# Feed-forward of a hybrid layer: down blocks that wait for thirds of the last product, and a final norm placed between a tile's adds

### What does this kernel compute?

```
def rms_norm(x, g):
    xf = x.astype(jnp.float32)
    y = xf * lax.rsqrt(jnp.mean(xf * xf, axis=-1, keepdims=True) + NORM_EPS)
    return (y * g.astype(jnp.float32)).astype(x.dtype)
...
    h2 = rms_norm(x, norm_ffn)
    gate, up = jnp.split(h2 @ w_ffn_in, 2, axis=-1)
    x = x + (jax.nn.silu(gate) * up) @ w_ffn_out
...
    y_prompt = rms_norm(xp, norm_final)
    y_sample = rms_norm(xs, norm_final)
```

### What was edited?

On TensorE, one wait for all products of a group is replaced by three: tiles 0 to 2 wait for all but the last two products, tiles 3 to 5 for all but the last, tiles 6 to 8 for all. On VectorE the final norm of tile f moves from behind the fourth add of tile f+1 to behind its first add. For the last tile (8), VectorE multiplies the first half by gamma as soon as its adds are done, and ScalarE multiplies that half by the reciprocal root afterwards; the second half is scaled on VectorE as before. The store of the first half of tile 8 waits for both halves.

```
@@ block.sync @@
-                    sp.wait_ge(s_fy, i + 1)
+                    sp.wait_ge(s_fy, min(i + 1 + (i == 16), 18))
@@ block.tensor @@
                     pe.wait_ge(s_w2, 4 * FIRST[gi + 1])
-                    pe.wait_ge(s_act, n)
                     if gi in (1, 2, 3, 4):
                         pe.wait_ge(s_sd, 8 * gi)
                     for ri in range(NR):
+                        if ri % 3 == 0:
+                            pe.wait_ge(s_act, n - 2 + ri // 3)
@@ block.vector @@
+                def final_norm(f):
+                    if f == 8:
+                        v.wait_ge(s_gam, 48)
+                        v.wait_ge(s_yo[0], 16 * 4)
+                        v.wait_ge(s_dx, 36 * 6 - 2)
+                        v.tensor_tensor(out=yo[0][:], in0=xn[:, 8, 0:1024], in1=gam[:, 0:1024], op=ALU.mult)
+                    v.wait_ge(s_fq, 4 * f + 4)
+                    v.tensor_reduce(out=small[:, 8:9], in_=ssq[:, f % 2, :], axis=mybir.AxisListType.X, op=ALU.add
+                                    ).then_inc(s_fm, 1)
+                    v.wait_ge(s_fs, f + 1)
+                    v.reciprocal(out=small[:, 11:12], in_=small[:, 10:11]).then_inc(s_fr, 1)
+                    v.wait_ge(s_fr, f + 1)
+                    v.wait_ge(s_gam, 48)
+                    for hf in range(f == 8, 2):
+                        i = 2 * f + hf
+                        H = slice(hf * 1024, (hf + 1) * 1024)
+                        if i >= 4:
+                            v.wait_ge(s_yo[i % 4], 16 * (i // 4))
+                        v.scalar_tensor_tensor(out=yo[i % 4][:], in0=xn[:, f, H], scalar=small[:, 11:12],
+                                               in1=gam[:, H], op0=ALU.mult, op1=ALU.mult).then_inc(s_fy, 1)
...
-                    for ri in range(NR + (gi == 5)):
-                        for cb in range(4 if ri < NR else 0):
+                    for ri in range(NR):
+                        for cb in range(4):
...
                             add(m, 0, ri, cb, s_dn, s_dx, 4 + cb)
                             m += 1
-                        if gi == 5 and ri:
-                            f = ri - 1
...
+                            if gi == 5 and cb == 0 and ri:
+                                final_norm(ri - 1)
+                final_norm(8)
@@ block.scalar @@
                     a.activation(out=small[:, 10:11], in_=small[:, 8:9], func=AF.Sqrt, scale=1.0 / D,
                                  bias=small[:, 12:13]).then_inc(s_fs, 1)
+                a.wait_ge(s_fr, 9)
+                a.activation(out=yo[0][:], in_=yo[0][:], func=AF.Copy, scale=small[:, 11:12]).then_inc(s_fy, 1)
```

### Where does the old version spend its time?

How to read it: one execution, slowest core, us unless ns; L and a number is a source line. 1 busy time by engine, 2 the same in 40 slices (tenths; PEclk the granted TensorE clock), 3 DMA queues, 4 the chain that set the end, 5 groups by cost and what they waited for, 6 DMA issues and landing times.

```text
span 2009.7 us, 32396 instructions; the slowest of 8 cores (2004.5 to 2009.7 us)
## 1 busy us (share of the span) xinstructions
PE 1839.9 (92%) x12056; PEld 1007.6 (50%) x12056; DVE 846.0 (42%) x1566; ACT 461.5 (23%) x1090; POOL 291.5 (15%) x293
## 2 busy tenths in 40 slices
PE   1999376989999998899999999999999999999997
PEld 1656243445454554445545545554555455546653
DVE  6688885873455555125151122113211311231127
ACT  3654622323344444013100000000000000000024
POOL 3002101000333422010102200210121012101000
PEclk9999588999999999899999999999999999999999
DMA  9752329793745845771749853993598289809604
GB/s 219 218 155 72 68 69 161 163 217 128 96 58 62 108 82 114 184 81 20 103 48 138 116 67 48 135 119 36 83 128 105 21 111 120 105 1 126 63 22 168
DMA packets 308282, 207.88 MB, mean 103 GB/s; under 512 B 203040, under 2 KB 279200, under 8 KB 304416
## 3 DMA queue, kind: packets, MB, share of 16 engines
q0 software_dynamic: 263200, 111.16, 47.3%
q1 hardware_dynamic: 44928, 94.65, 15.5%
HBM read 289.12 MB, written 27.82 MB: 158 GB/s over the span
## 4 chain that ended last, share of the span: by engine, by line
PE 58%; ACT 0%; issue 0%; DVE 0%; DVEq 0%; ACTq 0%
PE ps L1528 34%; PE ps L1552 17%; PE ps L1505 6%; PE ps L270 0%; PE ps L1541 0%; DVE actT L1593 0%; ACT sil L1643 0%; ACT sqs L1649 0%; DVEq L1450 0%; ACT mixT L302 0%; ACT small L1656 0%; DVE small L1616 0%; DVE small L1619 0%; DVEq L1592 0%; ACTq L1642 0%
## 5 line engine op out<-in xcount | busy, mean ns | idle before, releaser
L1528 PE MATMUL ps<-mixT,wgu 128*128 128x384 bf16 x4224 | 689.0, 326 | 1.5 <-ACT mixT L302 1.3
L1528 PEld LDWEIGHTS ps<-mixT,wgu 128*128 128x128 bf16 x4224 | 413.1, 98 | 275.9 <-issue 1.8
L1552 PE MATMUL ps<-w,actT 128*128 128x512 bf16 x1584 | 342.8, 379 | 9.6 <-DVE actT L1593 9.6
L1593 DVE TENSOR_TENSOR actT<-sil,ps 128x384 bf16<-128x384 f32 x132 | 73.1, 554 | 598.3 <-ACT sil L1643 598.3
L1562 DVE TENSOR_TENSOR xn<-xn,ps 128x512 f32<-128x512 f32 x252 | 171.8, 686 | 261.1 <-PE ps L1552 177.1
L1643 ACT ACTIVATE sil<-ps 128x384 f32<-128x384 f32 x132 | 64.8, 491 | 908.3 <-PE ps L1528 908.3
L1552 PEld LDWEIGHTS ps<-w,actT 128*128 128x128 bf16 x1584 | 154.6, 98 | 197.2 <-issue 11.8
L1479 POOL DMA_DIRECT2D wgu<-w_f x88 | 101.0, 1153 | 596.7 <-PE ps L1528 533.2
L417 PE MATMUL ps<-ring,wblk 128*128 128x384 bf16 (+1 forms) x768 | 127.1, 325 | 16.6 <-ACT ring L573 12.6
L1199 PE MATMUL ps<-wqg,hTo 128*128 128x512 bf16 x576 | 137.4, 382 | 0.0
L513 PE MATMUL ps<-xw,hTx 128*128 128x512 bf16 x512 | 121.1, 392 | 17.8 <-DMA xw<-w_in 13.9
(11 more groups left out here) (227 smaller groups left out, 1651.4 us busy)
## 6 DMA issues: line engine op xcount, KB each, us to landing
wgu<-w_f POOLq DMA_DIRECT2D x88, 512.0 KB, 9.7
w<-w_f POOLq DMA_DIRECT2D x11, 2048.0 KB, 17.6
xa<-xs SPq DMA_DIRECT2D x17, 1024.0 KB, 8.2
hTx<-hT_d SPq DMA_DIRECT2D x32, 512.0 KB, 6.8
xw<-w_in POOLq DMA_DIRECT2D x20, 512.0 KB, 11.9
xn<-xs SPq DMA_DIRECT2D x9, 1024.0 KB, 10.6
y<-yo SPq DMA_DIRECT2D x18, 512.0 KB, 2.7
hT_d<-ring SPq DMA_DIRECT2D x17, 512.0 KB, 9.0
```

The costliest lines, as they stand in the source:

```text
L1528: ins = pe.matmul(ps[pb + x][:, 0:cn], wgu[fc % 3][:, k, x, :], h2T[:, k, c0:c0 + cn], start=(k == 0), stop=(k == 15))
L1552: ins = pe.matmul(ps[4 + cb][:], actT[k][:, ri * 128:(ri + 1) * 128], w2[k // 4][:, k % 4, cb * 512:(cb + 1) * 512], start=(k == 0), stop= ...
L1593: v.tensor_tensor(out=actT[fi][:, c0:c0 + cn], in0=sil[n % 2][:], in1=ps[(n % 2) * 2 + 1][:, 0:cn], op=ALU.mult).then_inc(s_act, 1)
```

### How long did it take before?

| | before |
|---|---|
| measured time, median of 3 | 2012.93 us |
| profiled execution, its own time | 2011.26 us |
| its span on the slowest core (core 7) | 2009.7 us |
| TensorE busy | 1839.9 us, 92% |
| VectorE busy | 846.0 us, 42% |
| ScalarE busy | 461.5 us, 23% |
| gate and up matmuls (L1528) | 689.0 us |
| down matmuls (L1552) | 342.8 us |
| adds to the residual (L1562) | 171.8 us |
| mean granted TensorE clock of core 7 | 0.972 |

### What was predicted before the run?

TensorE was taken to bound the feed-forward; 9.6 us from six waits plus 2.6 us from the tail made 12.2 us, giving 2000.7 us, range 1998.8 to 2004.0.

### What happened to the run time?

Faster: a run takes 0.53% less time than it did.

| | before | after |
|---|---|---|
| measured time, median of 4 | 2013.85 us (2012.18 to 2015.83) | 2002.76 us (2001.18 to 2006.42) |
| profiled execution, its own time | 2011.26 us | 2002.63 us |
| its span on the slowest core | 2009.7 us (core 7) | 2001.1 us (core 0) |
| spans of the eight cores | 2004.5 to 2009.7 us | 1987.0 to 2001.1 us |
| waits of the down line on the product, slowest core | 9.6 us in 6 | none |

The ratio is 0.9947, 95% interval 0.9935 to 0.996: the kernel is faster by 0.4 to 0.65%, some 11 us. Executions in which the cores of one die ran at a lower clock are left out of every range here.

A forecast was written before the change was run, and what follows sets the result against it.

The forecast's parts named there:

- the tail: From TensorE's last matmul to the span's end: earlier norms and side-by-side scaling, less the stores' give-back, save 2.6 us.
- the hand-overs: Gate and up to down, six times: TensorE's waits for the last third's silu and product go, saving 9.6 us.
- clock rival: TensorE's clock falls as gaps close; one 50 us stretch at half clock adds 25 us, about 2026 us; slower: chance 0.02.
- The tail's norms: After TensorE's end: tile 7's norm moves ahead of tile 8's last three adds, so ScalarE's squares finish 2.3 us earlier.
- tile 7's norm starts near 1993.7: VectorE in the tail: this norm starts after tile 8's first add and ends near 1997.2, three adds following to 1999.1.
- The split of the last scaling and the stores: Kernel's end: scaling tile 8's halves side by side saves 1.24 us; second store issue and shared transfer give back 0.9 us.
- The order on VectorE: Smaller miss in the tail: tile 8's adds and stores delayed, only the tail's gain lost, about 2003.3 us; no separate chance.

### Why was the prediction right, and which of its terms were not?

**The main cause.** Six times in the kernel before TensorE stood still between the last gate and up matmul of a group and the first down matmul, while ScalarE's silu and VectorE's product of the last third ran: 9.6 us of waits. The first three down tiles read only the first third of the products, so the wait could go. With the three waits by thirds put alone into the kernel before, the time from the first unbroken stretch of gate and up (a fixed point ahead of all that was changed) to TensorE's last matmul fell from 1035.53 to 1024.95 us on the median core, and the measured ratio was 0.994 against 0.9947 for the whole change. That is the gain; the tail is a tenth of it.

**The sum.** It was forecast as 9.6 us at the hand-overs and 2.6 us in the tail, 12.2 us; the traces give 10.6 and 1.2, 11.8 us, on the median core. The total came out near in part by luck: one term was 1.0 us too small and the other 1.4 us too large.

**The hand-overs, 9.6 forecast and 10.6 measured: right in mechanism, one part left out.** The forecast took the row of waits as the whole price. That row counts from the end of the record of the last gate and up matmul to the start of the first down matmul. In an unbroken stream the next matmul starts before that record ends: matmuls of 384 columns start every 46.80 / 288 = 0.163 us, and the record of one lasts 0.33 us. A stop costs the idle time and this overlap too. The two matmuls on either side of the second hand-over, first in the kernel before (core 7), then after the change (core 0):

```profile
1173.53 0.33 PE L1528 MATMUL ps<-mixT,wgu 128*128 128x384 bf16 x1
...
1175.52 0.38 PE L1552 MATMUL ps<-w,actT 128*128 128x512 bf16 x1 [1.66 <-DVE actT L1593]
```

```profile
1175.06 0.33 PE L1528 MATMUL ps<-mixT,wgu 128*128 128x384 bf16 x1
1175.22 0.38 PE L1553 MATMUL ps<-w,actT 128*128 128x512 bf16 x1
```

From start to start it is 1.99 us before and 0.16 us after, 1.83 us less, and the idle time is 1.66 of that. Six times 0.16 us is the missing 1 us. It isn't lost inside the down product: the chain gives that 62.32 us after a stall and 62.16 us without one only because it counts from a start in the one case and from the end of a record in the other. From its first start to the next gate and up it is 1237.67 - 1175.52 = 62.15 us before and 1237.38 - 1175.22 = 62.16 us after. The Trainium skill, page "TensorE: Matmul & The Clock Gate", section "Single matmul latency", gives (398 + N) / 2.4 ns at full clock for a single matmul of N columns, 326 ns for 384 and 379 ns for 512. The records here have the same means, but their ends are modelled; the differences of starts above stand without them.

**No clock rival.** Closing the gaps was named as a way to lose time if TensorE's clock fell. It did not: after the change every stretch of 100 us from 1000 to 1900 us of the slowest core is 100.00 us busy at granted clock 1.00.

**The tail's norms, forecast 2.3 us earlier at the last sum, measured 1.2.** The step that failed is "tile 7's norm starts near 1993.7", that is 4.3 us ahead of TensorE's end. It starts 3.2 us ahead of it. The forecast let VectorE keep up with TensorE. In fact VectorE falls behind at the very first of the final norms, where ScalarE loads a table before the root. The timeline after the change, core 0:

```profile
1937.75 0.15 DVE L1573 TENSOR_REDUCE small<-ssq 128x1 f32<-128x4 f32 x1
1937.97 1.28 ACT L1665 ACT_TABLE_LOAD   x1 [1.05 <-DVE small L1573]
...
1946.03 0.16 DVE L1573 TENSOR_REDUCE small<-ssq 128x1 f32<-128x4 f32 x1 [1.14 <-ACT sqs L1658]
```

From this first sum to the second pass 8.28 us, and TensorE takes 62.16 / 9 = 6.91 us for a tile. After that VectorE hardly gains on it. It does the norm of one tile (3.5 us), then four adds in one go (2.5 us), and then waits 0.86 us for ScalarE, which can square the last three blocks only after those adds: a loop of 6.84 us from sum to sum (1980.52 to 1987.36), and 7.20 us once. At TensorE's pace from the first sum on, tile 7's norm would have started at 1937.75 + 7 x 6.91 = 1986.1, 1.3 us earlier than the 1987.36 measured. That is an estimate: no run leaves the table load out. As it is, the norm of tile 7 still runs when TensorE has finished. The three last adds therefore start at TensorE's end + 0.3 us instead of 0.8 us before it, and the squares and the last sum follow 1.1 us later than forecast.

**The split of the last scaling and the stores, forecast +1.24 and -0.9 us, measured together 0.** The change scales the two halves of the last tile side by side on ScalarE and VectorE. With this undone in the changed kernel the scalings ended 1.2 us later and the core at the same distance from TensorE's end, 10.58 against 10.63 us. Before the change the store of the first half already ran while VectorE scaled the second. Both halves, 1.05 MB, move at about 400 GB/s in 2.6 us from the first store on, and that burst sets the end. It starts when the first half is ready, 5.9 us behind TensorE's end with both halves on VectorE, and when both are ready, 6.0 us behind it, with the split: the same moment. The prediction gave back 0.9 us of the split's 1.24 for shared transfer; all of it had to go. The Trainium skill, page "DMA: Bandwidth & Descriptors", section "Where 436 GB/s comes from", puts the ceiling of a core's SBUF ports at 435 GB/s and says that between HBM and SBUF the HBM side binds, at about 358 GB/s for a core. The 387 to 427 GB/s in the full slices of the last burst lie between the two, so here the second figure did not bind.

**The order on VectorE.** The forecast named a second way to miss: an order on VectorE that delays tile 8's adds and takes the tail's whole gain, which would leave about 2003.3 us. The adds were delayed, and 1.2 us of the tail's gain stayed.

**The time itself.** 2000.7 us was forecast and 2002.76 us measured, 2.1 us more. Of that 0.4 us is the sum's miss on the median core. Another 0.9 us is the start of the sum: it went from 2012.93 us, and with a fourth execution the median of the kernel before is 2013.85 us. The last 0.7 us lies within what the slowest core varies by from one execution to the next (2001.18 to 2006.42 us after the change).

### What carries over to other kernels?

Where one matmul stage consumes what another engine makes of the last piece of the stage before, order the consumer so that its first tile needs only older pieces; one tile longer than the latency was enough here. With the whole product wanted at the second tile, a first tile of 3.45 us hid the latency of 1.65 us. Each stop costs more than its idle time, here 0.16 us more: in a stream the next matmul starts before the record of the last one ends, and after a stop it can't. To measure a change that is smaller than the spread of the executions, read a distance between two fixed points inside the kernel on all cores: it agreed within 0.05 us where the times varied by 5 us. At a kernel's end find what the last bytes wait for: where the last stores run as one burst without a hole, as here, the moment of the first store counts, and finishing the last piece sooner on a second engine bought nothing.

### What did the runs show that was not expected?

The cores' arrival at the feed-forward varies from execution to execution by more than this change is worth: 957.2 to 962.5 us in the profiled execution of the kernel before, 950.9 to 965.6 us after. It isn't the change's doing. In one later execution of the kernel before the spans ran from 1999.6 to 2015.5 us, and the variants show the same spread. The longer spans go with a slightly lower mean granted clock: in the six executions of the kernel before that ran beside the experiments the cores at 0.968 and 0.969 took 2014.2 to 2018.5 us, and those at 0.974 and 0.975 took 1999.6 to 2007.9 us. Part of the spread lies in the first 100 us. The windows of the kernel after, core 0 and then core 1 (they reach the feed-forward at 965.62 and 950.91 us):

```profile
50.00:100.00 50.00, 43.08 (x321) 27.39 (x319) 26.29 (x37) 27.10 (x36) 0.00 (x0) 0.93 0.70 188
```

```profile
50.00:100.00 50.00, 48.96 (x382) 32.00 (x381) 30.20 (x44) 30.75 (x40) 0.00 (x0) 1.00 0.79 222
```

Core 0 did 321 matmuls where core 1 did 382, with 188 GB/s against 222 and a clock of 0.93 against 1.00. Whether the lower clock or the slower supply of data came first was not tested, and stays open.
